# First k tiles of a decoder trunk: four of eight loads issued by ScalarE instead of SyncE

## The chip, the cores and the metric

The kernel runs on the 8 cores of one Trainium2 chip. Each core has TensorE (matmuls), VectorE, ScalarE and GpSimd (elementwise work), SyncE (which issues DMAs) and 16 DMA engines that bring data from HBM to SBUF. The cores work on separate tokens and don't talk to each other. The metric is the device time of the slowest core, in microseconds (us). Before the change it is 322.64 us, the median of 3 runs (322.43 to 322.69).

## The reference

One layer of a decoder trunk on 2048 tokens of width 1024, all in float32: sliding-window attention with sinks and ALiBi, a layer norm, a convolutional gated feed-forward part with a gated input embedding, and a second layer norm. Cut to what matters:

```python
def reference(x, p, ...):
    mix = sliding_window_attention(x, attn_w_qkv, attn_b_qkv, attn_sinks, attn_w_o)
    x = layer_norm(ALPHA * x + mix, ln1_g, ln1_b)
    ple = (p @ ple_w) * sigmoid(x @ ple_gate_w + ple_gate_b)
    ffn = conv_ffn(x, ffn_w_up, ffn_conv_w, ffn_conv_b, ffn_w_down)
    return layer_norm(ALPHA * x + ffn + ple, ln2_g, ln2_b)

def sliding_window_attention(x, w_qkv, b_qkv, sinks, w_o):
    qkv = x @ w_qkv + b_qkv            # the change touches the inputs of this product
    ...                                # blocks of 128 queries, window 128, softmax with a sink
    return out @ w_o
```

## The kernel before

Each core has 256 tokens, with 130 earlier ones for the attention window and the convolution, so `x` has 386 columns on it. The contraction over the width of 1024 is cut into 8 k tiles of 128 rows. A float32 product is made of three faster ones: each operand is split into a high part (ScalarE copies it to a rounded type) and a low part (VectorE or GpSimd subtracts the high part), and TensorE adds high by high, high by low and low by high.

The program is written out by hand for each engine; an engine runs its own list in order, and semaphores tie the lists together. The change concerns the first stage, `project_first` (L318 to L343): for each k tile it multiplies `x` by three blocks of weights, K, the first pair of Q heads, and V. Weights and `x` of one k tile lie together in one HBM array, `first_in[k]`, 128 rows of 770 float32 (3080 bytes a row, 385 KB a tile), and one DMA per tile brings them into `front[:, k, :]`. The tile raises `first_in_ok[k]`.

- SyncE issues the eight DMAs (L282 to L283), then `cols` (L284), the two halves of `q1`, the weights of the second pair of Q heads (L287), `table` (L288), small tables, and further weights by `load` (L280). All of these go on SyncE's one queue.
- ScalarE first loads a function table for an exp on a scrap (L765), then runs `first_high(k)` for each tile (L705): it waits for `first_in_ok[k]` and copies the high parts of `x` (`xh`) and of the weights (`wf`). The copies stand under the line of the helper `copy`, L696. The two halves of `q1` follow (L710).
- VectorE runs `first_low(k)` (L906): the low parts, at L908 for `x` and L910 for the weights.
- TensorE does 10 products of constants ahead (`keep_warm`, L498, the rows at L501), then nine products per tile (L335), then `project_q(1)` with `q1`, then the first block of scores (L386), the turned V, the second block of scores, and so on. The heads go two by two from there.
- GpSimd waits for `cols` and `table`, makes `bqs` (L1247) of them, and VectorE needs that in `add_q(0)` (L922), ahead of the first scores.

Of the kernel before, what the change touches and what calls it, by code (L numbers as in the profile page):

```python
# [26 lines left out]
KT = D // P  # L27
# [6 lines left out]
NK = WINDOW + NQ  # L34
# [17 lines left out]
FIRST_W = EARLY * P  # L52
# [42 lines left out]
def build(nc, first_in, pT_in, w_q, w_o, w_ple, w_gate, w_up, w_down, columns, tables, halo_tables, sinks,  # L95
# [4 lines left out]
    with ExitStack() as ctx:  # L100
# [16 lines left out]
        def share(*tensors):  # L117

            place = room(max(sum(size(s) for _, s, _ in ts) for ts in tensors))
            made = []  # L120
            for ts in tensors:
                o = place
                for name, shape, dt in ts:
                    made.append(nc.alloc_sbuf_tensor_at(name, shape, dt, offset=o))
                    o += size(shape)
            return made
# [8 lines left out]
        front = nc.alloc_sbuf_tensor_at("front", [P, KT, FIRST_W + NK], F32, offset=first_at)  # L135
# [46 lines left out]
        def sem(name):  # L182
            return ctx.enter_context(nc.semaphore(name))

        raw_in = [sem(f"raw_in{i}") for i in range(RAW)]
        first_in_ok = [sem(f"first_in_ok{i}") for i in range(KT)]
# [66 lines left out]
        def added_by(f):  # L253

            return sum(part > 0 for _, _, part in RESIDUAL[:max(0, f - SUMS_FROM + 1)])

        def used(kind, i):

            return w_used, UNIT[kind, i] + 1

        def low_done(u):

            return (w_lo_ve, lows_before(u + 1, True)) if low_on_vector(u) else (w_lo_gp, lows_before(u + 1, False))
# [10 lines left out]
        @block.sync  # L274
        def _(sp):
            def load(u):
                kind, i = ORDER[u]
                if u >= RAW + EARLY:
                    sp.wait_ge(*low_done(u - RAW))
                sp.dma_start(raw[u % RAW][:, :], weights[kind](i)).then_inc(raw_in[u % RAW], 16)  # L280

            for k in range(KT):  # L282
                sp.dma_start(front[:, k, :], first_in[k, :, 0:FIRST_W + NK]).then_inc(first_in_ok[k], 16)  # L283
            sp.dma_start(cols[:, :], columns[:, :]).then_inc(cols_in, 16)  # L284
            for i in range(2):
                s = slice(i * HALF, (i + 1) * HALF)
                sp.dma_start(raw[UNIT["q", 1]][:, s], weights["q"](1)[:, s]).then_inc(q1_in[i], 16)  # L287
            sp.dma_start(table[:, :], tables[:, :]).then_inc(table_in, 16)  # L288
            sp.dma_start(sink_b[:, :, :].rearrange("p a j -> p (a j)"), sinks[0, :].partition_broadcast(P)).then_inc(sinks_in, 16)
            sp.dma_start(hal[0:HR, :], halo_tables[:, :]).then_inc(hal_in, 16)  # L290
            load(4)
            sp.dma_start(p_raw[:, :, :], pT_in[:, :, :]).then_inc(p_in, 16)
            for u in range(5, UNIT["o", 0]):
                load(u)
            for row, to in ((ln1_g, g1_b), (ln1_b, b1_b), (gate_b, gate_bb)):
                sp.dma_start(to[:, :], row[0, :].partition_broadcast(P)).then_inc(rows1_in, 16)
            for u in range(UNIT["o", 0], UNIT["ug", 1]):
                load(u)
            sp.wait_ge(*used("o", 0))
            for row, to in ((ln2_g, g2_b), (ln2_b, b2_b)):  # L300
                sp.dma_start(to[:, :], row[0, :].partition_broadcast(P)).then_inc(rows2_in, 16)
            for u in range(UNIT["ug", 1], len(ORDER)):
                load(u)
            for b, half in ((0, 0), (0, 1), (1, 0), (1, 1)):
                sp.wait_ge(y_ve, 2 * b + half + 1)
                sp.dma_start(out[b, :, half * HALF:(half + 1) * HALF],
                             y[:, b, half * HALF:(half + 1) * HALF]).then_inc(stored, 16)
            sp.wait_ge(stored, 16 * 2 * TB)
# [385 lines left out]
        def _(sc):  # L694
# [66 lines left out]
                copy(ple[:, b, i * HALF:(i + 1) * HALF], bank[B_PLE[i][b]][:, :]).then_inc(ple_ok, 1)  # L761


            sc.wait_ge(ones_ok, 1)
            sc.activation(hesink[0:HR, :], ones[0:HR, 0:KV], ACT.Exp)  # L765
            for k in range(KT):
# [623 lines left out]
```

## Time and profile before

| what | value |
|---|---|
| median of 3 runs | 322.64 us |
| the profiled execution | 322.54 us |
| its span, slowest core (6) | 320.6 us |
| spans of the 8 cores | 319.7 to 320.6 us |
| TensorE matmul busy | 309.9 us, 97% |
| VectorE, ScalarE, GpSimd busy | 65%, 56%, 56% |
| mean DMA rate | 173 GB/s |
| loads of `first_in`: issue to landing, median | 7.9 us |

The span runs from the first to the last instruction of the slowest core; the profiled execution's own time has about 2 us around it. Times in the rows are counted from the start of the span. PE is TensorE and PEld its weight loads, DVE is VectorE, ACT ScalarE, POOL GpSimd, and SPq the DMA queue of SyncE. TensorE is busy nearly all the time, so what matters is when it starts and what stops it in between; its stops in the first 25 us lie in the stage that waits for `first_in`.

### The profile page before, as it was taken

To read this page: it belongs to the slowest core of one execution; us is meant where nothing else is said; L and a number is where in the kernel's file an instruction comes from. 1 tells how busy PE (TensorE), PEld (TensorE's weight loads), DVE (VectorE), ACT (ScalarE), POOL (GpSimd) and SP (SyncE) were. 2 spreads that over 40 slices of the span, in tenths; PEclk is the share of its full clock that TensorE was granted. 3 is DMA by queue.
4 is the path that set the end of the run, shared out by engine and by line. 5 is a ranking of instruction groups with operands and counts; after the bars stand their busy time and mean duration, and the time that the engine had idled before them with its cause. 6 is when DMAs were issued, how large, how long until landed. Compare 5 with 4: busy or idle time off the path is not lost.

```text
span 320.6 us, 5886 instructions; the slowest of 8 cores (319.7 to 320.6 us)
## 1 busy us (share of the span) xinstructions
PE 309.9 (97%) x2233; PEld 285.1 (89%) x2233; DVE 207.2 (65%) x393; ACT 181.0 (56%) x329; POOL 178.4 (56%) x97
## 2 busy tenths in 40 slices
PE   8999999999999999999999999999999999999991
PEld 8989999779997888989999999999999999999980
DVE  2686867759966655385656666666666666663564
ACT  4659869777216419875555555555555555555400
POOL 1034762409831626999995566565555556598400
PEclk9999999999999999999999999999999999999997
DMA  7999812407493496439675667677666666654003
GB/s 185 294 341 298 271 45 96 133 3 201 145 271 105 118 272 203 144 129 252 199 216 148 184 180 194 196 198 194 198 180 188 182 176 171 216 146 125 0 18 115
DMA packets 16332, 55.57 MB, mean 173 GB/s; under 512 B 1952, under 2 KB 2096, under 8 KB 16304
## 3 DMA queue, kind: packets, MB, share of 16 engines
q1 hardware_dynamic: 16304, 55.19, 58.8%
q8 instruction: 18, 0.29, 0.4%
q14 instruction: 10, 0.08, 0.1%
HBM read 54.13 MB, written 1.05 MB: 172 GB/s over the span
## 4 chain that ended last, share of the span: by engine, by line
PE 81%; DVE 5%; ACT 4%; DMA 4%; SPq 2%; issue 2%; DVEq 1%; POOL 0%; ACTq 0%; POOLq 0%
PE bank L314 25%; PE bank L315 24%; PE bank L316 24%; DMA table<-tables 4%; PE bank L427 2%; PE bank L406 2%; SPq L283 1%; PE bank L386 1%; DVE w4l L904 1%; PE bank L556 1%; PE bank L520 1%; ACT prob L724 1%; PE bank L441 1%; PE bank L537 1%; ACT front L724 1%
## 5 line engine op out<-in xcount | busy, mean ns | idle before, releaser
L870 ACT ACTIVATE tap<-bank,cols 128x256 f32<-128x256 f32 x44 | 24.8, 565 | 59.6 <-PE bank L316 59.5
L1171 DVE SCALAR_TENSOR_TENSOR tap<-bank,cols,tap 128x256 f32<-128x256 f32 x44 | 21.3, 483 | 52.7 <-ACT tap L870 52.7
L1238 POOL TENSOR_TENSOR w5l<-raw,w5h 128x1024 fp32r<-128x1024 f32 x14 | 35.1, 2510 | 25.4 <-ACT w5h L696 25.4
L1238 POOL TENSOR_TENSOR w2l<-raw,w2h 128x1024 fp32r<-128x1024 f32 x14 | 35.6, 2542 | 24.2 <-ACT w2h L696 24.2
L1238 POOL TENSOR_TENSOR w0l<-raw,w0h 128x1024 fp32r<-128x1024 f32 x13 | 32.2, 2479 | 11.9 <-ACT w0h L696 11.9
L1238 POOL TENSOR_TENSOR w3l<-raw,w3h 128x1024 fp32r<-128x1024 f32 x13 | 33.3, 2561 | 6.1 <-ACT w3h L696 6.1
L904 DVE TENSOR_TENSOR w4l<-raw,w4h 128x1024 fp32r<-128x1024 f32 x11 | 26.6, 2419 | 0.4 <-ACT w4h L696 0.4
L316 PE MATMUL bank<-x1h,w5l 128*128 128x258 f32 x88 | 24.9, 283 | 0.0
L314 PE MATMUL bank<-x1h,w5h 128*128 128x258 f32 x88 | 24.8, 282 | 0.0
L315 PE MATMUL bank<-x1l,w5h 128*128 128x258 f32 x88 | 24.8, 282 | 0.0
L1173 DVE SCALAR_TENSOR_TENSOR bank<-bank,cols,tap 128x256 f32<-128x256 f32 x44 | 21.7, 492 | 3.7 <-issue 0.4
L316 PE MATMUL bank<-x1h,w2l 128*128 128x258 f32 x80 | 22.7, 284 | 0.0
L314 PE MATMUL bank<-x1h,w0h 128*128 128x258 f32 x80 | 22.7, 283 | 0.0
L316 PE MATMUL bank<-x1h,w3l 128*128 128x258 f32 x80 | 22.7, 283 | 0.0
L315 PE MATMUL bank<-x1l,w2h 128*128 128x258 f32 x80 | 22.6, 283 | 0.0
L314 PE MATMUL bank<-x1h,w3h 128*128 128x258 f32 x80 | 22.6, 283 | 0.0
L315 PE MATMUL bank<-x1l,w3h 128*128 128x258 f32 x80 | 22.6, 282 | 0.0
L315 PE MATMUL bank<-x1l,w0h 128*128 128x258 f32 x80 | 22.5, 282 | 0.0
L314 PE MATMUL bank<-x1h,w2h 128*128 128x258 f32 x80 | 22.5, 282 | 0.0
L316 PE MATMUL bank<-x1h,w0l 128*128 128x258 f32 x80 | 22.4, 280 | 0.0
L904 DVE TENSOR_TENSOR w1l<-raw,w1h 128x1024 fp32r<-128x1024 f32 x10 | 22.4, 2235 | 0.0
L696 ACT ACTIVATE w4h<-raw 128x1024 fp32r<-128x1024 f32 x15 | 15.9, 1059 | 6.3 <-PE bank L316 4.3
(351 smaller groups left out, 1058.5 us busy)
## 6 DMA issues: line engine op xcount, KB each, us to landing
raw<-w_up SPq DMA_DIRECT2D x44, 512.0 KB, 5.7
raw<-w_down SPq DMA_DIRECT2D x22, 512.0 KB, 3.5
raw<-w_o SPq DMA_DIRECT2D x8, 512.0 KB, 3.7
raw<-w_gate SPq DMA_DIRECT2D x8, 512.0 KB, 5.5
front<-first_in SPq DMA_DIRECT2D x8, 385.0 KB, 7.9
raw<-w_q SPq DMA_DIRECT2D x6, 512.0 KB, 13.1
raw<-w_ple SPq DMA_DIRECT2D x2, 512.0 KB, 5.1
g_b<-ln_g SPq DMA_DIRECT2D x2, 512.0 KB, 7.4
```

The lines of the kernel that those rows point to most:

```text
L314: pe.matmul(o, a[0], b[0], start=start, stop=False, skip_group_check=True)
L315: pe.matmul(o, a[0], b[1], start=False, stop=False, skip_group_check=True)
L316: return pe.matmul(o, a[1], b[0], start=False, stop=stop, skip_group_check=True)
L406: last = pe.transpose(bank[B_S[j % 2][b]][:, (2 * kt + h) * P:(2 * kt + h + 1) * P], prob[j % 2][:, b * KV + h, kt * P:(kt + 1) * P], iden ...
L427: last = pe.matmul(bank[B_PV[j % 2]][h * HD:(h + 1) * HD, first:end], v[:, t, h * HD:(h + 1) * HD], probT[j % 2][:, slots, h * P:(h + 1) * ...
L696: return sc.activation(o, i, ACT.Copy)
L724: last = sc.activation(prob[j % 2][:, b * KV + h, :], prob[j % 2][:, b * KV + h, :], ACT.Exp, scale=-1.0, bias=negm[:, j % 2, b, h:h + 1], ...
L870: sc.activation(tap[a][:, :], up_bank(kind, f)[:, HALO:NQ], ACT.Identity, scale=cols[:, c + 2:c + 3], bias=cols[:, c + 3:c + 4]).then_inc( ...
L904: ve.tensor_tensor(w[1][:, :], raw[u % RAW][:, :], f32(w[0][:, :]), ALU.subtract).then_inc(w_lo_ve, 1)
L1171: ve.scalar_tensor_tensor(tap[a][:, :], src[:, 1:1 + TOK], cols[:, c + 1:c + 2], tap[a][:, :], ALU.mult, ALU.add)
L1173: return ve.scalar_tensor_tensor(src[:, 0:TOK], src[:, 0:TOK], cols[:, c:c + 1], tap[a][:, :], ALU.mult, ALU.add)
L1238: gp.tensor_tensor(w[1][:, :], raw[u % RAW][:, :], f32(w[0][:, :]), ALU.subtract).then_inc(w_lo_gp, 1)
```

## The change

The loop on SyncE issues the tiles 0, 2, 4 and 6 alone. The tiles 1, 3, 5 and 7 are issued by ScalarE, on its own DMA queue, as the first thing that it does: ahead of its wait for `ones`, its table load and its copies. What is loaded, where to, and which semaphore it raises stay the same, and so does all that follows.

```diff
-            for k in range(KT):
+            for k in range(0, KT, 2):
                 sp.dma_start(front[:, k, :], first_in[k, :, 0:FIRST_W + NK]).then_inc(first_in_ok[k], 16)
...
+            for k in range(1, KT, 2):
+                sc.dma_start(front[:, k, :], first_in[k, :, 0:FIRST_W + NK]).then_inc(first_in_ok[k], 16)
             sc.wait_ge(ones_ok, 1)
             sc.activation(hesink[0:HR, :], ones[0:HR, 0:KV], ACT.Exp)
             for k in range(KT):
```

On ScalarE, at the start of its list, it stands thus before (`xh` and `wf` are the high parts of a tile, `front` the tile):

```order
L765 ACT_TABLE_LOAD
L765 ACTIVATE hesink<-ones 16x2
L696 ACTIVATE xh<-front 128x386
L696 ACTIVATE wf<-front 128x3x128
L696 ACTIVATE xh<-front 128x386
```

and thus now:

```order
L765 DMA front<-first_in 128x770 x4
L767 ACT_TABLE_LOAD
L767 ACTIVATE hesink<-ones 16x2
L696 ACTIVATE xh<-front 128x386
L696 ACTIVATE wf<-front 128x3x128
L696 ACTIVATE xh<-front 128x386
```

Four DMAs stand ahead of the table load; the copies keep their order.

On SyncE, at the start of its queue (`raw` takes weights, here those of `q1`):

```order
 L274 UNCONDITIONAL_BRANCH
-L283 DMA front<-first_in 128x770 x8
+L283 DMA front<-first_in 128x770 x4
 L284 DMA cols<-columns 128x202
 L287 DMA raw_52<-w_q 128x512 x2
```

Four of the eight tiles are gone from it, and `cols`, `q1` and `table` behind them stand four places nearer the front.

## Rows read from the trace of the kernel before

**Rows 1.** SyncE's queue in order of time: start us, us, engine, line, what, count.

```profile
0.73 4.67 SPq L283 DMA_DIRECT2D front<-first_in  x8
```

**Rows 2.** L283's DMAs together: lengths of the issue, and time from issue to landing.

```profile
L283 SPq DMA_DIRECT2D front<-first_in x8: 368/432/1102, 0.7 to 4.7; - x8
...
DMA to landing us min/median/max: 3.1/7.9/11.2
```

**Rows 3.** Windows, core 6: each engine's busy us (instructions), PEclk, DMA share, GB/s.

```profile
1.60:5.00 3.40, 3.40 (x18) 3.40 (x18) 0.63 (x2) 1.54 (x4) 0.12 (x1) 1.00 1.02 245
5.00:10.00 5.00, 4.89 (x26) 4.42 (x26) 2.46 (x5) 2.35 (x6) 0.00 (x0) 1.00 0.93 254
10.00:15.00 5.00, 4.81 (x31) 4.57 (x30) 3.72 (x8) 3.30 (x8) 0.00 (x0) 1.00 0.99 283
15.00:20.00 5.00, 4.97 (x33) 4.50 (x32) 3.42 (x7) 2.70 (x5) 0.72 (x1) 1.00 1.04 338
```

**Rows 4.** ScalarE in order of time; in brackets its idle time before and what ended it.

```profile
0.72 1.28 ACT L765 ACT_TABLE_LOAD   x1 [0.72 <-PEq L1382]
...
3.81 0.53 ACT L696 ACTIVATE xh<-front 128x386 fp32r<-128x386 f32 x1 [1.60 <-DMA front<-first_in]
...
6.45 0.53 ACT L696 ACTIVATE xh<-front 128x386 fp32r<-128x386 f32 x1 [1.70 <-DMA front<-first_in]
...
12.79 0.53 ACT L696 ACTIVATE xh<-front 128x386 fp32r<-128x386 f32 x1 [0.90 <-DMA front<-first_in]
...
13.76 0.53 ACT L696 ACTIVATE xh<-front 128x386 fp32r<-128x386 f32 x1
...
15.90 0.53 ACT L696 ACTIVATE xh<-front 128x386 fp32r<-128x386 f32 x1 [1.20 <-DMA front<-first_in]
```

**Rows 5.** TensorE's matmuls in order of time, core 6, from the warm-up to the second scores.

```profile
0.98 4.63 PE L501 MATMUL bank<-ones 128*128 128x128 f32 x20 [0.98 <-POOL ones L1219]
5.27 1.21 PE L335 MATMUL bank<-xh,wf 128*128 128x386 f32 x3
6.27 0.70 PE L335 MATMUL bank<-xl,wf 128*128 128x386 f32 x3
...
13.87 0.71 PE L335 MATMUL bank<-xh,wf 128*128 128x386 f32 x3 [0.19 <-ACT wf L696]
...
16.31 1.39 PE L335 MATMUL bank<-xh,wf 128*128 128x386 f32 x6
...
18.01 0.64 PE L335 MATMUL bank<-xh,wf 128*128 128x386 f32 x3
18.61 0.39 PE L314 MATMUL bank<-xh,w3h 128*128 128x258 f32 x1
...
23.45 0.39 PE L386 MATMUL bank<-kh,qh 64*128 64x256 f32 x2 [0.18 <-DVE ql L927]
```

**Rows 6.** ScalarE in order of time, core 2: the last tile.

```profile
15.16 0.53 ACT L696 ACTIVATE xh<-front 128x386 fp32r<-128x386 f32 x1 [0.18 <-DMA front<-first_in]
```

**Rows 7.** The cores: span from first to last instruction, mean granted TensorE clock.

```profile
core 2: 319.7 us, clock 0.995
...
core 6: 320.6 us, clock 0.994
```

**Rows 8.** The chain that ended last, in order of time: start us, us, what.

```profile
7.61 11.27 DMA table<-tables
19.03 0.73 POOL bqs L1247
19.79 0.55 DVE bank L922
```

**Rows 9.** The page's DMA queues: packets, MB, share of 16 engines' span.

```profile
q1 hardware_dynamic: 16304, 55.19, 58.8%
```

**Rows 10.** All engines in order of time: TensorE's weight load ahead of the second scores.

```profile
23.45 0.19 PEld L386 LDWEIGHTS bank<-kh,qh 64*128 64x128 f32 x2 [0.47 <-DVE ql L927]
```

## The prediction

> **What bounds the kernel now.** I read the page first and the list of the cores, then SyncE's queue, the windows of the first 25 us, ScalarE and TensorE in order of time, and last the chain of work that ended last. The profiled execution took 322.54 us for a span of 320.6, so 1.94 us lie around the span; its time stands 0.10 under the median of 322.64. Time on the path counts one for one, and I put the sum on the median.
>
> The change touches the first 19 us alone, and that stage is bound by data. SyncE has queued all eight tiles of `first_in` by 5.40 us [rows 1], while they land 3.1 to 11.2 us after their issue [rows 2]. The DMA engines are at 93 to 102% from 1.6 us on, yet the rate is 245 to 283 GB/s, against 338 in the stretch after it [rows 3]. ScalarE splits each tile as it comes: tile 0 at 3.81, tile 1 at 6.45, tile 7 at 15.90 [rows 4]. TensorE ends the last products of tile 7 at 18.01 + 0.64 = 18.65 [rows 5], that is 2.75 us after the tile came, and then goes on with `q1`. From there TensorE is nearly never idle, so a late start is carried to the end. Two cores bear this out: ScalarE begins tile 7 at 15.90 on core 6 and at 15.16 on core 2 [rows 4, 6], and their spans are 320.6 and 319.7 [rows 7]: 0.74 us of landing, 0.9 us of span.
>
> A second path ends almost together with the first: `table` lands about 18.9, GpSimd makes `bqs` of it at 19.03, VectorE takes that at 19.79 [rows 8]. If tiles came earlier and `table` didn't, this path would hold the start.
>
> **Part 1: the issue on SyncE.** Four DMAs of 0.43 us (median) go [rows 2], so `cols`, both halves of `q1` and `table` are queued some 1.7 to 2.4 us sooner (the upper end takes in the slow one of 1.10). This is worth nothing by itself: `table` was issued at 7.61 and took 11.27 us to land [rows 8], almost all of it the queue ahead of it. The same bytes still have to go through the same engines before it.
>
> **Part 2: the issue on ScalarE.** Its four DMAs stand ahead of its table load and of everything else. No row shows a DMA issued there. The nearest rows are SyncE's: 0.37 at the least, 1.10 at the most [rows 2], so 1.5 to 4.4 us for four; I take four times the median, 1.7 us. Then the table load (1.28) and a small exp (some 0.2) follow, and the first split could begin at 0.72 + 1.7 + 1.5 = 3.9 us, instead of 3.81 [rows 4]. That is hidden even if tile 0 comes as before, as tile 1 comes 2.6 us later. At 1.10 each it would be 6.6 us, which costs 0.3 to 0.5 us if tiles still come singly, and nothing if tile 0 is as late as that anyway (part 3).
>
> **Part 3: the order in which tiles land.** This is the term that decides. Now one queue brings one tile after the other. With two queues on the same 16 engines, tile 0 and tile 1 move at once, at half the rate each, and so on: I take it that tiles come in pairs, each pair when its second tile came before. The ground for this is that the page, for the one queue (named q1 there), counts 16304 packets for 55.19 MB [rows 9], 3.4 KB each, which is one row of a tile per packet, so packets of the two queues can alternate. Tile 0 then comes at about 6.4 instead of 3.8, and tiles 6 and 7 both at about 15.9.
>
> The early end is cheap. From a tile's coming to its first product TensorE needs 1.08 us (12.79 to 13.87 for tile 5 [rows 4, 5]). It would start at 6.45 + 1.08 = 7.5 and do 72 products; between 13.87 and 16.31 it does 15 in 2.44 us [rows 5], 0.163 each, so 11.7 us, and end at 19.2 if it never waited.
>
> The late end costs. Tiles 5 and 6 already came almost together in the trace: ScalarE begins them at 12.79 and 13.76 [rows 4], with no wait between. TensorE's first product of that pair is at 13.87; the last product of tile 6 is the third of the row at 16.31, so it ends at 16.80 [rows 5]. A pair thus takes 16.80 - 12.79 = 4.0 us, against 2.75 for the single last tile. So the stage ends at 15.9 + 4.0 = 19.9, 1.25 us later than 18.65. This is after the 19.2 of the early end, so the late end decides.
>
> Some of it is given back. TensorE sits idle 0.18 us [rows 5], and its weight load 0.47 [rows 10], before the second block of scores at 23.45, waiting for VectorE's chain. That chain hangs on `bqs` (19.76) and so does not move as far as TensorE does. I take 0.35 off, the middle. **Sum: 1.25 - 0.35 = +0.9 us**, 323.5 us. `table` has then about 1 us of slack.
>
> **The rivals.**
> *Whole tiles alternate* (nothing changes). If the engines take a whole tile's rows from one queue before they turn to the other, tiles land 0, 1, 2, ... as now, and only ScalarE's issue time is left: 0 to 0.5, likeliest 0, 322.6. For it speaks that each engine has just 8 rows of a tile; against it, the packet count above. The Trainium skill, "DMA: Bandwidth & Descriptors", section "Queues, rings and completion order", states that an engine goes round its queues packet by packet and typically drains 9 to 17 descriptors before it switches; a tile is about that much per engine, so by this page the order would stay and the sum would be 0. The packets of this trace, one row each, speak rather for the finer mixing, but no row shows two full queues.
>
> *Two queues move more* (faster). Until 15 us the engines are busy but at 245 to 283 GB/s; the next stretch has 338 [rows 3]. If a row held up in one queue lets the other go on, the tile stage could reach that. Now the windows have moved the eight tiles' 3.15 MB (0.83 by 5 us, 1.27 by 10, the rest at 283) by 13.7 us; tile 7 is begun at 15.9, as the last engine lags 2.2 behind. At 338 from 1.6 us on, the bytes are there at 10.9 and the last pair at 13.1, ending at 17.1; halfway to that rate (mean 304) at 14.2, ending at 18.2. The early end caps it: the first pair (0.79 MB) takes 2.3 to 2.6 us from 1.6, and 0.6 more until ScalarE begins, as for tile 0 now (0.39 MB at 245 end at 3.2, begun at 3.81). So TensorE starts at 5.6 to 5.9 and needs until 17.3 to 17.6. The gain is 18.65 - 17.3 = 1.35 at most, 0.45 halfway; I take 0.8: 321.8. Against it: the share of busy time leaves no hole, and the 338 belongs to longer rows. The Trainium skill says on the same page, in "Issuing engines are not separate DMA queues", that spreading the issue saves only sequencer time, which by part 1 would make the gain 0.
>
> *TensorE starts slowly* (slower still). The 20 warm-up products end at 0.98 + 4.63 = 5.61 [rows 5], and tile 0 is there before. The first three products of tile 0 take 1.21 us and start 0.33 apart (5.27 to 6.27), twice the later 0.163: that is the lower of TensorE's two levels (1.2 against 2.4 GHz), though the window lists 1.00 as granted there [rows 3]. With tile 0 at 6.4, TensorE idles from 5.6 to 7.5, and the rise may come later. One tile at the lower level costs 9 x 0.17 = 1.5 us, so the stage ends at 19.2 + 1.5 = 20.7, 0.8 beyond the pair's end: 324.3.
>
> *It doesn't do what it says*: if ScalarE's DMAs wait for SyncE's, the odd tiles come late. I fold this into the last rival, as its price is alike.
>
> **How the numbers follow.** Pairs 0.45, whole tiles alternate 0.23, two queues move more 0.24, TensorE starts slowly 0.08. A difference of 0.2%, 0.65 us, is about what a measurement can tell from no change. Faster by that: most of the third case, 0.18. Slower: the last case and most of the first (its sum runs from 0.5, with a landing 0.4 sooner, to 1.1, with only 0.18 given back), 0.48. Within: what is left, 0.34. The likeliest time is 323.5; the pairs' own range is 323.1 to 323.8. The range for 8 in 10 takes in all but the ends of the faster case and of the slow start: 321.6 to 324.4.
>
> **What would show it.** In the changed profile: ScalarE's first rows as four DMAs of about 0.4 us, and its table load at 2.5 instead of 0.72. Tiles in pairs: the first split about 6.0 to 6.5, then two without a wait between, a gap, two more; the last pair at 15.5 to 16. TensorE's first `q1` product at about 19.9 instead of 18.61, its second scores block at 24.3 instead of 23.45, and all later stages shifted alike. I am wrong if the first split stays at about 4 and tiles come singly, or if the rate between 1.6 and 15 us goes well over 283 GB/s and tile 7 comes before 15.

## The result and the profile after

The changed kernel takes **325.34 us** (median of 5 runs, 325.14 to 325.72), the kernel before 322.64 us (5 runs on the same chip, 322.43 to 322.82). That is 2.70 us more, a ratio of 1.008 [1.0068, 1.0092] (the interval of 95%): slower by 0.8%. The prediction was 323.5 us with a range of 321.6 to 324.4. The sign is right; the loss is three times as large, and the time lies outside the range. The profiled execution took 325.5 us for a span of 323.7, against 322.54 and 320.6 before.

The first view is the list of cores: span and mean granted TensorE clock of each.

```profile
core 0: 319.9 us, clock 0.995
core 1: 322.4 us, clock 0.989
core 2: 322.5 us, clock 0.989
core 3: 320.8 us, clock 0.995
core 4: 323.7 us, clock 0.986
core 5: 320.8 us, clock 0.995
core 6: 319.8 us, clock 0.995
core 7: 322.9 us, clock 0.989
```

Before, the eight spans lay within 0.9 us (319.7 to 320.6; two of them in [rows 7]). Now they lie 3.9 us apart. Of each two neighbours (0 and 1, 2 and 3, 4 and 5, 6 and 7) one lost 2.4 to 3.7 us. Of the other four, the cores 0 and 6 are 0.6 and 0.8 us under their old spans, and 3 and 5 are 0.8 us over. The clock column goes with it in this run: 0.995 on these four, 0.989 or less on the others. It doesn't in every run: in another of the five the cores 0 and 4 have the longest spans, 323.4 and 323.5, at 0.996. So I read the slowest core, 4, beside a good one, 0.

ScalarE on core 4 in order of time (start us, us, engine, line, what; in brackets its idle time before and what ended it). This answers to [rows 4].

```profile
0.72 3.02 ACTq L765 DMA_DIRECT2D front<-first_in  x4
3.77 1.28 ACT L767 ACT_TABLE_LOAD   x1 [3.77 <-issue]
...
7.40 0.53 ACT L696 ACTIVATE xh<-front 128x386 fp32r<-128x386 f32 x1 [2.13 <-DMA front<-first_in]
...
8.24 0.51 ACT L696 ACTIVATE xh<-front 128x386 fp32r<-128x386 f32 x1
...
10.04 0.53 ACT L696 ACTIVATE xh<-front 128x386 fp32r<-128x386 f32 x1 [0.88 <-DMA front<-first_in]
...
15.37 0.53 ACT L696 ACTIVATE xh<-front 128x386 fp32r<-128x386 f32 x1 [0.68 <-DMA front<-first_in]
...
16.21 0.51 ACT L696 ACTIVATE xh<-front 128x386 fp32r<-128x386 f32 x1
```

The tiles do come in pairs: 7.40 with no wait before 8.24, then a wait, and at the end 15.37 and 16.21. ScalarE's four issues took 3.02 us (2.05 on core 0), the table load starts at 3.77, and ScalarE still waits 2.13 us for data before its first split. So its own lateness is hidden. But the first split comes 3.6 us later than the 3.81 of [rows 4], and 3.1 us later than on core 4 itself before (4.30).

TensorE on core 4, from the warm-up to the second scores, answers to [rows 5].

```profile
0.98 3.88 PE L501 MATMUL bank<-ones 128*128 128x128 f32 x20 [0.98 <-POOL ones L1221]
8.48 1.20 PE L335 MATMUL bank<-xh,wf 128*128 128x386 f32 x3 [3.62 <-ACT wf L696]
9.47 1.06 PE L335 MATMUL bank<-xl,wf 128*128 128x386 f32 x3
...
14.41 0.64 PE L335 MATMUL bank<-xl,wf 128*128 128x386 f32 x3
...
21.97 0.65 PE L335 MATMUL bank<-xh,wf 128*128 128x386 f32 x3
22.46 0.29 PE L314 MATMUL bank<-xh,w3h 128*128 128x258 f32 x1
...
27.22 0.39 PE L386 MATMUL bank<-kh,qh 64*128 64x256 f32 x2 [0.21 <-DVE ql L929]
```

Here is the loss. TensorE ends its warm-up at 4.86, is idle for 3.62 us, and begins the 72 products at 8.48 instead of 5.27. From then on it never waits for a tile. The 48 products from 14.41 to 21.97 take 7.56 us, 0.1575 each. The first 21, from 8.48 to 14.41, take 5.93 us, 0.28 each, and three of them take 1.06 to 1.20 us together where later ones take 0.64. `q1` starts at 22.46 instead of 18.61. These 3.85 us add up: 3.21 for the late first product, plus 5.93 - 21 x 0.1575 = 2.62 for the slow products, less the 2.0 that the old kernel itself lost in this stage to waits and to its slow first tile (18.61 - 5.27 - 72 x 0.1575).

The windows name the slow products: busy us (instructions) of PE, PEld, DVE, ACT and POOL, PEclk, DMA share, GB/s. The first four rows are core 4, the last one is core 0. They answer to [rows 3].

```profile
1.60:5.00 3.40, 3.26 (x19) 3.07 (x18) 0.00 (x0) 1.23 (x1) 0.12 (x1) 1.00 0.87 201
5.00:10.00 5.00, 1.52 (x5) 1.55 (x6) 1.97 (x4) 2.03 (x6) 0.00 (x0) 0.73 0.94 264
10.00:15.00 5.00, 5.00 (x21) 5.00 (x21) 3.49 (x8) 3.53 (x8) 0.00 (x0) 0.59 1.00 286
15.00:20.00 5.00, 5.00 (x34) 5.00 (x33) 3.02 (x6) 2.84 (x6) 0.20 (x1) 1.00 1.01 349
...
1.60:5.00 3.40, 3.40 (x18) 3.40 (x18) 0.00 (x0) 1.49 (x2) 0.12 (x1) 1.00 1.02 279
```

The granted clock is 0.73 and 0.59 where [rows 3] have 1.00: after the idle stretch TensorE is at its lower level (1.2 GHz) until about 14.1 us (0.59 over 5 us is 4.1 us at half and 0.9 at full), in a stretch in which it is busy all the time (5.00 of 5.00). The last column tells why core 4 starved. From 1.6 to 5 us core 0 got 279 GB/s and core 4 got 201. Over the chip the cores 0, 3, 5 and 6 got 274 to 281 and the cores 1, 2, 4 and 7 got 181 to 201; before, all eight lay between 222 and 262. Each two neighbours together get much the same as before (456 to 482 now, 471 to 506 before). The stretches from 5 to 15 us move 264 and 286 GB/s, before 254 and 283: the second queue brings no more data.

The page's DMA queues for 1.6 to 5 us on core 4 (packets, MB, share) show two full queues side by side, q1 of SyncE and q10 of ScalarE:

```profile
q1 hardware_dynamic: 123, 0.37, 53.4%
q10 hardware_dynamic: 103, 0.32, 33.6%
```

By then 0.69 MB had moved, nearly two tiles, and neither tile was complete.

On core 0 the first pair is there early enough (ScalarE, then TensorE):

```profile
5.20 0.53 ACT L696 ACTIVATE xh<-front 128x386 fp32r<-128x386 f32 x1 [0.89 <-DMA front<-first_in]
...
6.28 0.72 PE L335 MATMUL bank<-xh,wf 128*128 128x386 f32 x3 [0.66 <-ACT wf L696]
...
18.70 0.29 PE L314 MATMUL bank<-xh,w3h 128*128 128x258 f32 x1
```

Its first three products take 0.72 us, the higher level, TensorE had been idle for 0.66 us alone, and `q1` starts at 18.70, as before the change (18.61), with a span of 319.9.

Core 5 prices the lower level nearly by itself. Its first split (5.20), its start and its idle time are those of core 0, but its first products are slow:

```profile
6.28 1.20 PE L335 MATMUL bank<-xh,wf 128*128 128x386 f32 x3 [0.66 <-ACT wf L696]
...
19.57 0.29 PE L314 MATMUL bank<-xh,w3h 128*128 128x258 f32 x1
```

`q1` starts 0.87 us later than on core 0 and the span is 320.8, 0.9 us longer. The granted clock is listed as 1.00 on core 5 in all windows up to 15 us, though 1.20 us for three products is the lower level. So the length of the products is the surer sign, here and below.

The chain of waits on core 4 starts with that first pair and goes straight into TensorE; compare [rows 8], where `table` stood in it.

```profile
0.73 6.65 DMA front<-first_in
...
8.48 13.97 PE bank L335 x71
```

GpSimd makes `bqs` at 18.40 instead of 19.03, so `table` is off the path. After the second scores little is different: 323.7 - 27.2 = 296.5 us are left, against 320.6 - 23.5 = 297.1 before.

### The profile page after: what moved, and what is told of

Same layout as the page of the kernel before. It is cut to its first block, busy times and chain, and to the rows that moved or that the text cites. A ratio compares the mean times of both kernels' runs of the same rounds, so it can differ in the third digit from the quotient of the medians.

```text
span 323.7 us, 5886 instructions; the slowest of 8 cores (319.8 to 323.7 us)
## 1 busy us (share of the span) xinstructions
PE 310.2 (96%) x2233; PEld 286.4 (88%) x2233; DVE 206.6 (64%) x393; ACT 180.5 (56%) x329; POOL 177.9 (55%) x97
## 4 chain that ended last, share of the span: by engine, by line
PE 85%; DVE 5%; ACT 4%; DMA 2%; issue 2%; DVEq 1%; POOL 0%; ACTq 0%
PE bank L314 25%; PE bank L316 24%; PE bank L315 24%; PE bank L335 4%; PE bank L427 2%; DMA front<-first_in 2%; PE bank L406 2%; PE bank L386 1%; DVE w4l L906 1%; PE bank L556 1%; PE bank L520 1%; ACT prob L724 1%; PE bank L441 1%; PE bank L537 1%; ACT front L724 1%
## 5 line engine op out<-in xcount | busy, mean ns | idle before, releaser
L696 ACT ACTIVATE w4h<-raw 128x1024 fp32r<-128x1024 f32 x15 | 15.9, 1058 | 6.2 <-PE bank L316 4.2
## 6 DMA issues: line engine op xcount, KB each, us to landing
raw<-w_q SPq DMA_DIRECT2D x6, 512.0 KB, 13.5
```

The source lines that it names most:

```text
L696: return sc.activation(o, i, ACT.Copy)
```

## The experiments

Three theories were to be told apart. **Late end**: the pair of tiles 6 and 7 ends the stage late (the prediction's). **Early end**: tile 0 has to share the engines with tile 1, TensorE starts late, and its clock falls in between. **Issue**: what ScalarE or a second queue costs as such. Each kernel was measured beside the kernel before on the same chip; the medians of the latter were 322.65, 323.11 and 323.23 on the three chips, so ratios are compared, not times.

### Only tile 1 moves (from the kernel before)

```diff
-            for k in range(KT):
+            for k in (0, 2, 3, 4, 5, 6, 7):
                 sp.dma_start(front[:, k, :], ...)
...
+            for k in (1,):
+                sc.dma_start(front[:, k, :], ...)
```

> Only tile 1 is issued by ScalarE; tiles 0, 2, 3, 4, 5, 6, 7 by SyncE in order. The first two tiles come as a pair, the others one by one, so there is a late first tile and no last pair. Theory 'early end with the clock': nearly all the loss, 324.5 to 325.3. Theory 'late end': 322.4 to 322.8, as before. Theory 'issue': a quarter of the loss, about 323.3.

Measured: 325.44 us, 1.0085 [1.0072, 1.0098], against 1.008 for the full change. ScalarE and TensorE on the slowest core, 5:

```profile
0.72 0.40 ACTq L765 DMA_DIRECT2D front<-first_in  x1
...
7.29 0.53 ACT L696 ACTIVATE xh<-front 128x386 fp32r<-128x386 f32 x1 [4.63 <-DMA front<-first_in]
...
8.37 1.20 PE L335 MATMUL bank<-xh,wf 128*128 128x386 f32 x3 [3.53 <-ACT wf L696]
...
22.39 0.29 PE L314 MATMUL bank<-xh,w3h 128*128 128x258 f32 x1
```

The whole loss is there with a single issue of 0.40 us and with tiles 2 to 7 one by one on their old queue. The late end and the issue fall; the early end stands. Again one core of each two neighbours is late, this time 0, 2, 5 and 7 (177 to 205 GB/s from 1.6 to 5 us; the others 271 to 286).

### The changed kernel, TensorE kept busy longer

```diff
-WARM_START, WARM_LN1 = 10, 5
+WARM_START, WARM_LN1 = 22, 5
```

> The changed kernel with 22 instead of 10 warm-up products, so that TensorE stays busy until the first pair of tiles is there; all else as changed. Theory 'early end with the clock' (the first pair comes at 7.4 us on the slowest core, TensorE idles 3.6 us, its clock falls, and 72 products from 8.5 us on set the end of the stage): the clock's part goes, the late start stays, 8.5 + 11.7 = 20.2 against 22.5 now and 18.65 before, so 323.4 to 324.2 us. Theory 'late end' (the last pair decides, as in the prediction): no change, 325.3. Theory 'issue' (ScalarE's time for issuing and the later table load decide): no change, 325.3.

Measured: 324.17 us (323.43 to 324.61), 1.0043 [1.003, 1.0056]. TensorE, slowest core (1):

```profile
0.98 8.04 PE L501 MATMUL bank<-ones 128*128 128x128 f32 x44 [0.98 <-POOL ones L1221]
8.78 0.72 PE L335 MATMUL bank<-xh,wf 128*128 128x386 f32 x3
...
20.24 0.29 PE L314 MATMUL bank<-xh,w3h 128*128 128x258 f32 x1
```

With the warm-up up to the first product, three products take 0.72 us from the start, the higher level, and `q1` starts at 20.24, though TensorE begins later than in the changed kernel (8.78 against 8.48). The change loses 1.17 us less. So by the medians some 1.2 of the 2.70 us are the clock's in this stage, and some 1.5 are left.

What is left isn't the late start alone. Long after the stage, core 1 ran at the lower level once more:

```profile
68.00:72.00 4.00, 3.78 (x23) 2.72 (x25) 1.02 (x4) 2.01 (x4) 0.07 (x1) 0.57 0.01 4
```

The other seven cores list 1.00 there, and the longest of their spans is 321.7, against 322.8 on core 1. Without this fall the profiled execution would have come to about 323.5 us (an estimate, 324.61 - 1.1): nearer 0.9 for the late start and 1.8 for the clock. The same fall stands on one core each in the profiles of four other kernels below, and in none of before and after the change; what sets it off was not tried.

### The kernel before, TensorE started late without touching a DMA

Two kernels. One waits after the warm-up until the third tile is split:

```diff
             keep_warm(WARM_START)
+            pe.wait_ge(x_hi, 3)
```

> The kernel before, where TensorE waits after its 10 warm-up products until tile 2 is split (about 8.6 us) ahead of its first product; no DMA is changed, all tiles come singly as before. This makes the late start with the idle time. Theory 'late start and clock add up': the whole loss of the change, 325.0 to 325.7, with the clock falling on some cores. Theory 'late start alone': 324.0 to 324.3. Theory 'the pairs decide': 322.6 to 323.3.

Measured: 326.73 us, 1.0094 [1.0062, 1.0126]. TensorE on the slowest core, 0:

```profile
0.98 4.55 PE L501 MATMUL bank<-ones 128*128 128x128 f32 x20 [0.98 <-POOL ones L1220]
9.40 1.23 PE L335 MATMUL bank<-xh,wf 128*128 128x386 f32 x3 [3.88 <-ACT xh L697]
...
23.62 0.29 PE L314 MATMUL bank<-xh,w3h 128*128 128x258 f32 x1
```

and its windows:

```profile
5.00:10.00 5.00, 1.12 (x5) 0.92 (x5) 2.56 (x6) 2.22 (x6) 0.00 (x0) 0.87 0.94 268
10.00:15.00 5.00, 5.00 (x19) 5.00 (x18) 3.71 (x8) 3.52 (x8) 0.00 (x0) 0.50 1.01 284
```

Tiles come one by one on one queue, tile 0 as early as ever, and the loss of the change is there in full, with the same pattern: idle, then the lower level (0.50) while busy. TensorE starts 0.9 us later here than in the changed kernel (9.40 against 8.48), and the time is above the 325.0 to 325.7 expected. A late start with the idle time ahead of it is enough as a cause.

The other keeps TensorE busy up to a late start (the edit of the warm-up above, now in the kernel before):

```diff
-WARM_START, WARM_LN1 = 10, 5
+WARM_START, WARM_LN1 = 22, 5
```

> The kernel before with 22 instead of 10 warm-up products, so that TensorE is busy until about 8.5 us and starts tile 0 then, at its higher level; no DMA is changed. This is the late start by itself. Theory 'late start and clock add up': 8.5 + 11.7 = 20.2 for the end of the stage, 324.0 to 324.3, as with the longer warm-up in the changed kernel. Theory 'the pairs at the end decide': less, 322.6 to 323.3, as no tile comes later than before.

Measured: 324.55 us, 1.0022 [1.0004, 1.0041], with the first product at 8.82 and `q1` at 20.27 on core 6. By the ratio it costs 0.7 us, by the medians 1.3, as this chip's runs scattered more; and core 6 has the later fall of the clock too (0.64 and 0.51 between 68 and 72 us), with a span of 322.9 against 321.6 of the next core. The kernel starts 0.6 us before the kernel with the wait (8.82 against 9.40) and is 2.2 us faster (324.55 against 326.73, on the same chip). Late but warm is cheap; late and cold is not.

### The kernel before with a short warm-up

```diff
-WARM_START, WARM_LN1 = 10, 5
+WARM_START, WARM_LN1 = 4, 5
```

> The kernel before with 4 instead of 10 warm-up products, so that TensorE idles from about 2.9 to 5.3 us; no DMA is changed and tile 0 comes as before. This prices the clock by itself. Theory 'clock': the rise comes some us later, 9 to 20 products run at the lower level, 0.17 us more each, 323.5 to 325. Theory 'late start alone': 322.6, as tile 0 is there at the same time.

Measured: 323.20 us, 0.9999 [0.9984, 1.0015]: no loss over the runs, and the expectation of one missed. All eight cores of the profile do show slow first products (1.20 us for three). With tiles coming singly these have slack, as TensorE waits for the next tile anyway, and most of them hide there: `q1` starts at 18.62 to 19.23 on six cores, 18.30 to 19.04 on the eight before. On cores 5 and 4 it starts at 19.81 and 20.63, and core 4 has the longest span, 322.1 (320.0 before). So the lower level costs most on top of a late start, when little wait is left for it to hide in.

### ScalarE late, its DMAs not

```diff
+            for o in (ple[:, 0, :], ple[:, 1, :], ...):
+                copy(..., ones[...].to_broadcast([P, KT, P]))
```

These are copies of constants ahead of the first split, which add work that nobody uses.

> The kernel before, with ScalarE kept busy for about 3 us after its table load by three copies of a constant into tiles that are written later, so that it can split tile 0 from about 5.2 us on instead of 3.8. No DMA is changed. This is part 2 of the prediction by itself, at the length that the changed kernel shows (ScalarE free at 4.3 to 5.3 us). Theories 'order' and 'clock': 322.5 to 323.2, TensorE starts at about 6.4, nearly without idle time after its warm-up. Theory 'issue': 324 to 325.3.

Measured: 323.44 us, 1.0007 [0.9992, 1.0021], with the first split at 4.96 or 4.97 on every core instead of 3.81 to 4.62. A delay of this size on ScalarE costs nothing that these runs can tell. It is a little less than what the change makes (ScalarE is ready at 5.27), so it doesn't cover the last 0.3 us; the single issue of 0.40 us above does.

### ScalarE issues four small loads of something else

```diff
+            for i in range(4):
+                sc.dma_start(idle_tile[:, i, :], sinks[0, :].partition_broadcast(P)).then_inc(idle_in, 16)
```

> The kernel before, with all eight tiles on SyncE, and four small DMAs of 8 KB each (copies of the sinks into a scratch tile that nothing reads) issued by ScalarE ahead of its other work. This is ScalarE's issue time by itself: its table load and first split come later, the tiles' order stays. Theories 'early end' and 'late end': 322.5 to 323.0, since tile 0 would be split about 0.3 to 1.5 us later, which the stage has to spare. Theory 'issue': most of the loss, 324.5 to 325.3.

Measured: 326.77 us, 1.0132 [1.0102, 1.0163], and none of the theories had it. It was meant to price the issue alone and doesn't. ScalarE on core 3, then the DMA queues there from 5 to 13 us:

```profile
0.72 1.85 ACTq L767 DMA_DIRECT2D idle_tile<-sinks  x4
...
12.96 0.52 ACT L698 ACTIVATE xh<-front 128x386 fp32r<-128x386 f32 x1 [2.49 <-DMA front<-first_in]
```

```profile
q1 hardware_dynamic: 586, 1.61, 63.7%
q10 hardware_dynamic: 412, 0.02, 2.7%
```

In the same stretch before the change (core 6):

```profile
q1 hardware_dynamic: 805, 2.16, 94.8%
```

The second queue moved 0.02 MB in 412 packets, and the first moved 0.55 MB less; tile 3 is split at 12.96 instead of 9.53. SyncE's issue of its eight tiles is slower too, 7.69 us instead of the 4.67 of [rows 1]. So four small loads on a second queue, with rows of 64 bytes, went with a quarter less on the first. How, these rows don't tell, and it isn't what happens in the changed kernel, whose rate from 5 us on is the old one.

### Tile 0 alone, pairs later

```diff
-            for k in range(KT):
+            for k in (0, 1, 2, 4, 6):
                 sp.dma_start(front[:, k, :], ...)
...
+            first_high(0)
+            for k in (3, 5, 7):
+                sc.dma_start(front[:, k, :], ...)
+            for k in range(1, KT):
```

> SyncE issues tiles 0, 1, 2, 4, 6; ScalarE issues 3, 5, 7 on its own queue only after it has split tile 0 (about 4.8 us). So the early tiles come one by one as before, and the later ones in pairs, the last pair too. Theory 'early end with the clock': 322.4 to 323.3, as TensorE starts at 5.3 us and its clock rises as before; what is left is the last pair's share. Theory 'late end': 323.5 to 325.3, with the last pair ending at 19.9 or later. Theory 'issue': three quarters of the loss or less, 324 to 324.7.

Measured: 327.95 us, 1.0165 [1.0152, 1.0179]; every theory missed. ScalarE on core 4:

```profile
4.41 0.42 ACTq L768 DMA_DIRECT2D front<-first_in  x1
...
14.13 0.52 ACT L696 ACTIVATE xh<-front 128x386 fp32r<-128x386 f32 x1 [4.81 <-DMA front<-first_in]
```

The line's DMAs took 9.7 to 12.2 us from issue to landing. By 4.41 us SyncE had queued its five tiles, `cols` and a half of `q1`. The tiles 4 and 6, which are needed later, landed by 11.7 us at the latest and `cols` at 13.5, ahead of tile 3; that was split at 14.13 (10.09 on this core before), and TensorE starved in the middle of the stage. So this says nothing on pairs at the end. It does show that a second queue was no fast lane for what was issued late, nor a slower one: SyncE's `cols`, `q1` and `table`, issued at 3.2 to 5.2 us, took 10.3 to 13.0 us to land.

### Pairs without a second queue, and a second queue without pairs

Three kernels cut tiles of 128 rows into two DMAs of 64, and ScalarE waits for both halves. On one queue, the halves of two tiles interleaved (0, 1, 0, 1, then 2, 3, 2, 3, ...):

```diff
+            for a in range(0, KT, 2):
+                for r in (slice(0, P // 2), slice(P // 2, P)):
+                    for k in (a, a + 1):
+                        sp.dma_start(front[r, k, :], first_in[k, r, 0:FIRST_W + NK]).then_inc(first_in_ok[k], 16)
```

> One queue, SyncE's, as before, but each tile is loaded in two halves of 64 rows, in the order first half of tile 0, first half of tile 1, second half of 0, second half of 1, and so on. This makes the pairs without ScalarE and without a second queue. Theory 'order' (what hurts is that the first tile waits for half of the second, then the clock): tile 0 is split 0.7 to 1.5 us later than before, so part of the loss, 323.2 to 325.3. Theory 'second queue' (two queues on the same engines hurt by themselves): as before but for the halves, 322.4 to 322.9.

On one queue, the halves in the old order (`range(KT)` and `(a,)` in the two loops):

> The control for the pairs on one queue: the same 16 half tiles on SyncE's queue, in the order of the tiles (both halves of 0, both of 1, and so on). Both theories: 322.4 to 323.2, the price of 16 instead of 8 DMAs alone; what the pairs cost is their time less this one's.

On two queues, tiles 0 to 3 with one half on each, so that the order stays:

```diff
+                r = slice(0, P // 2 if k < 4 else P)
+                sp.dma_start(front[r, k, :], ...)
...
+            for k in range(4):
+                sc.dma_start(front[P // 2:P, k, :], ...)
```

> Two queues, but the order of the tiles kept: the tiles 0 to 3 are loaded half by SyncE (rows 0 to 63) and half by ScalarE (rows 64 to 127), the tiles 4 to 7 by SyncE alone. Theory 'order': the first split at 4 to 5 us, TensorE starts without a long idle time, 322.4 to 323.6 (the halves cost something by themselves, as on one queue). Theory 'second queue' (two queues on the same engines hurt by themselves): 324.5 to 325.5, tile 0 late though nothing is ahead of it.

Measured: 325.38 us, 1.007 [1.0051, 1.0089] for the pairs; 324.40 us, 1.0044 [1.0024, 1.0065] for the halves in order; 324.49 us, 1.0029 [1.001, 1.0047] for the two queues. All three are above what 'order' expected of them, and the third touches what 'second queue' expected; the halves in order answer that, as they cost as much on one queue. The halves alone cost 1.3 us: SyncE's 16 DMAs take 10.15 us to issue instead of 4.67, and on core 4 the last tile is split at 17.43 (15.26 on this core before). On top of them, pairs cost another 1.0 us without any second queue, though the intervals overlap. On their slowest core, 2, ScalarE and then TensorE come to the last pair thus:

```profile
16.95 0.53 ACT L698 ACTIVATE xh<-front 128x386 fp32r<-128x386 f32 x1 [1.49 <-DMA front<-first_in]
...
18.04 0.72 PE L337 MATMUL bank<-xh,wf 128*128 128x386 f32 x3 [0.40 <-ACT wf L698]
...
20.97 0.29 PE L316 MATMUL bank<-xh,w3h 128*128 128x258 f32 x1
```

Here TensorE waits for the last pair, and `q1` starts 4.0 us after that pair's first split: this is the late end, at the 4.0 us that the prediction took for it. With the halves in order, a single last tile takes 2.6 to 3.1 us. So these two kernels show the late end, and the early one is hidden by it. A second queue that keeps the order splits tile 0 at 4.79 to 5.20 us on all cores and costs no more than the halves on one queue. So the order in which tiles complete costs, with one queue or two; a second queue by itself shows no price here.

## Why the prediction went wrong, point by point

**What bounds the kernel, held.** The first 19 us are bound by data, and a late start is carried to the end: what comes after the second scores differs by 0.6 us. The two cores that the prediction took as a sign are a loose one: their `q1` starts 0.31 us apart (18.61 and 18.30) for 0.9 us of span.

**Parts 1 and 2, held.** The earlier issue of `table` bought nothing that counts. ScalarE's four issues took 3.02 us on core 4 and 2.05 on core 0, within the 1.5 to 4.4 of the prediction, though the table load at 3.77 is later than its 2.5; it stayed hidden behind the first tile.

**Part 3, the order of landing, held.** Tiles land in pairs on nearly all cores, the last pair split between 14.3 and 16.8 us; the first split, taken at 6.4, is at 5.20 to 7.64. The rival of whole tiles alternating falls, and that of more data with it (264 and 286 GB/s against 254 and 283). The prediction's remark that the 338 GB/s belong to longer rows doesn't hold: from 15 to 20 us the kernel before moved 1.69 MB in 855 packets, 2.0 KB each, shorter than a tile's 3080 bytes. The order that the prediction worked out from the Trainium skill, "DMA: Bandwidth & Descriptors", section "Queues, rings and completion order" (9 to 17 descriptors before an engine switches, so whole tiles in turn), did not come: on core 4 the first loads of the two queues landed 6.6 and 6.8 us after their issue. The Trainium skill, "DMA: Bandwidth & Descriptors", section "Issuing engines are not separate DMA queues", says that DMAs of several issuing engines interleave on the same 16 DMA engines and that issuing from several saves sequencer time alone. This trace agrees: the two queues moved 0.37 and 0.32 MB side by side, and no more data came in all. In this kernel the interleaving cost 2.70 us.

**"The early end is cheap" is the step that failed.** The prediction took tile 0 at 6.4 us, one time for all cores, the start at 7.5, and 72 products at 0.163 us, all at the higher level, to end at 19.2. On the slowest core tile 0 was split at 7.40, the start was at 8.48, and 21 products ran at the lower level, 2.62 us more; they ended at 22.46. Both halves of the loss are measured by the changed kernel with the longer warm-up: 1.5 us for the late start and 1.2 for the clock by the medians, nearer 0.9 and 1.8 without the later fall of the clock. The single-tile kernel shows that this end makes the whole loss by itself.

The rival *TensorE starts slowly* had the mechanism, an idle stretch from 5.6 to 7.5 and then the lower level, but at a chance of 0.08 and priced at one tile (9 x 0.17 = 1.5 us) on top of a start at 7.5. It was 21 products and a start 1 us later. The trace of before could have said more on its weight: core 6 began at the lower level right behind the warm-up [rows 5], while on the other seven cores the first three products took 0.71 to 0.82 us. So the level at the start differed between cores already.

**"The late end costs", +1.25, didn't count on the slow cores.** On core 4 the last pair was split at 15.37 and 16.21, and TensorE reached its products only after 19. Where nothing else was late, the 4.0 us for a pair were about right: from its first split to `q1` it took 4.40 us on core 0 (14.30 to 18.70) and 4.06 on core 6 (14.45 to 18.51). But there the pair landed sooner than the 15.9 taken, and `q1` starts within 0.1 us of the 18.61 of [rows 5]. In the pairs on one queue, where it landed at 16.95, this end did decide. The forecast of slower rested on this term, and so its sign was luck: right for the wrong reason.

**The give-back of 0.35 was near nothing** on core 4: second scores at 27.22 against 23.45, +3.77, for +3.85 at `q1`, with the same wait for VectorE's chain ahead of them (0.21 against 0.18). VectorE's chain waits for TensorE's products (3.93 us ahead of 22.43), and `bqs` no longer holds it. Some 0.6 us came back later in the kernel, for no reason that was looked into.

**Not settled.** Why one core of each two neighbours gets its first pair at 5.2 to 5.6 us and the other at 7.1 to 7.6, and why it is another one in each kernel and from run to run (core 0 has 319.9 us in one run and 323.4 in the next), wasn't tried. Were all at 5.6, the change would cost nothing by the cores 0 and 6 and 0.8 us by the cores 3 and 5, which began at the lower level.

## What to carry to other kernels

Two queues that started together shared the engines here, so the first tile came as late as the second: where a consumer starts on the first piece, keep the head of the stream alone on the engines, and look at both ends of the reordered stream. TensorE, starting later, also started at a lower clock here, so price the start with the rows at the lower level and not with those of the steady state. And read all cores, as the slowest one sets the time: here two of the eight showed no loss at all.

## What was not expected of the hardware

- With whole tiles on two queues at the start, the rate of neighbouring cores split 274 to 281 against 181 to 201 GB/s (1.6 to 5 us); with one queue it was 222 to 262, and with half tiles on two queues 185 to 223, with no such split.
- TensorE, idle for 3.62 us between warm-up and first product, ran at granted clocks of 0.73 and 0.59 in the windows from 5 to 10 and 10 to 15 us, though busy all through the second.
- Two cores with the same start (6.28 us) and the same idle time ahead of it (0.66 us) began at different levels: 0.72 and 1.20 us for three products.
- With four loads in rows of 64 bytes on a second queue, which moved 0.02 MB from 5 to 13 us, the kernel took 4.1 us more.
- Loads issued on the second queue at 4.4 us and later landed 9.7 to 12.2 us after their issue, while the first queue's own loads of that time took 10.3 to 13.0.
- With the longer warm-up, the granted clock of one core fell to 0.57 from 68 to 72 us, though TensorE was busy for 3.78 of these 4 us.
